# Seven block products for the gate and value columns of a SwiGLU layer, with one of four weight sums on GpSimd

## The edit

Of the 22 pairs of a layer the first two stay as they were (stage `first`). The other 20 are taken with the seven products of the Winograd form of Strassen's scheme: the 1024 x (gate 128, value 128) weights of a pair are a 2 x 2 grid of blocks of 512 x 128, the activations a 2 x 2 grid of 512 x 260. A product is 4 chunks x 3 terms, 12 matmuls of 260 columns, so a pair has 84. The four activation sums are made once a layer, in `first`. Four weight sums are made for each pair: two in one VectorE operation (T1 and T3, 1024 columns), T2 by VectorE, and T4 by GpSimd, in place in `w_raw`. The partial results are added in PSUM, with copies (`snap`) by ScalarE in between. `w_h` and `w_l` are a ring of seven blocks of 512 columns, one for each product. The hidden columns are now done in three parts (8, 8 and 6 tiles), each followed by its share of `w_out`. The diff, cut to its core:

```diff
-FA, FB = 12, 10
+PARTS = dict(a=(0, 8), b=(8, 8), c=(16, 6))
+LEAD = 2
-SLOT = 12 * P
+SLOT = DC * P
+Q = SLOT // 2
+RING = 7 * Q
...
+BLOCK = dict(P1=0, P2=1, P5=2, P7=3, P6=4, P4=5, P3=6)
...
-        w_h = sb("w_h", [P, 2, SLOT], F32R)
-        w_l = sb("w_l", [P, 2, SLOT], F32R)
+        w_h = sb("w_h", [P, RING], F32R)
+        w_l = sb("w_l", [P, RING], F32R)
... SyncE, loads of the unit four ahead
+                        if kind_of(stage) != "fast":
                             sp.wait_ge(*unit_mark("w_lo", stage, i, k))
+                        elif k == 0:
+                            sp.wait_ge(*at("t4", 1))
+                            sp.wait_ge(*at("g1_lo", 1))
+                        else:
+                            sp.wait_ge(*at("g2_lo", 1))
+                        load(sp, *then)
... GpSimd
+            def whole_sums(stage, n):
+                for p in range(n):
+                    at, k = marks.here(stage, p), slot_of(stage, p, 0)
+                    pool.wait_ge(*at("t2", 1))
+                    G.tensor_tensor(w_raw[:, k + 1, 0:Q], tsum[:, 2 * Q:3 * Q], w_raw[:, k, Q:2 * Q], ALU.add
+                                    ).then_inc(S["t4"], 1)
... ScalarE, fast stage
+                for p in range(n):
+                    at = marks.here(stage, p)
+                    if p:
+                        snap(p - 1, 3, "P7")
+                        group_hi(stage, p, 3)
+                    snap(p, 1, "P1")
+                    act.wait_ge(*marks.product(stage, p, "P2"))
+                    if p < n - 1:
+                        group_hi(stage, p + 1, 1)
...
+                    if p:
+                        silu_late(p - 1)
+                    act.wait_ge(*at("c11", 1))
+                    act.wait_ge(*at("h_raw", -1))
+                    C.activation(sil[:, p % 2, 0:HALF], c11_t[:, p % 2], ACT.Silu).then_inc(S["sil0"], 1)
+                    if p:
+                        act.wait_ge(*marks.product(stage, p - 1, "P3"))
+                    group_hi(stage, p, 2)
+                    snap(p, 2, "P6")
+                    if p:
+                        h_hi(p - 1)
... VectorE
+            def pair_sums(stage, p):
+                at, n = marks.here(stage, p), slot_of(stage, p, 0)
+                dve.wait_ge(*arrived(stage, p, 0))
+                dve.wait_ge(*arrived(stage, p, 1))
+                if p:
+                    dve.wait_ge(*at("g3_lo", 0))
...
+                V.tensor_tensor(tsum[:, 0:2 * Q].rearrange("p (a b) -> p a b", a=2), ends, shared, ALU.add
+                                ).then_inc(S["t13"], 1)
+                dve.wait_ge(*at("t13", 1))
+                dve.wait_ge(*at("t4", 0))
+                V.tensor_tensor(tsum[:, 2 * Q:3 * Q], tsum[:, 0:Q], w_raw[:, n + 1, Q:2 * Q], ALU.add).then_inc(S["t2"], 1)
+
+            def group_lo(stage, p, g):
+                src = w_raw[:, slot_of(stage, p, g // 2), :] if g != 3 else tsum
+                dve.wait_ge(*marks.here(stage, p)(f"g{g}_hi", 1))
+                a, e = {1: (0, 2), 3: (2, 5), 2: (5, 7)}[g]
...
+                V.tensor_tensor(w_l[:, a * Q:e * Q], src[:, 0:(e - a) * Q], w_h[:, a * Q:e * Q].bitcast(F32), ALU.subtract
+                                ).then_inc(S[f"g{g}_lo"], 1)
... VectorE, fast stage
+                for p in range(n):
+                    at = marks.here(stage, p)
+                    if p:
+                        late_up(p - 1)
+                    if p >= 2:
+                        hidden_lo(p - 2)
+                    if p:
+                        group_lo(stage, p, 3)
...
+                    V.tensor_tensor(c11_t[:, p % 2], ps[:, 4 * (p % 2) + 1, 0:HALF], snaps[:, p % 2, 0], ALU.add
+                                    ).then_inc(S["c11"], 1)
+                    if p < n - 1:
+                        pair_sums(stage, p + 1)
+                        group_lo(stage, p + 1, 1)
+                    else:
+                        split_lo(dve, "down" + stage[4:], 0, 0)
+                    if p:
+                        early_up(p - 1)
+                        hidden(p - 1)
+                    group_lo(stage, p, 2)
... TensorE, fast stage (in order: P1, P2, P4 and P3 of the pair before, P6, P5, P7)
+                def product(p, name, bank, fresh):
+                    hi, lo = rows[name]
+                    out = ps[:, 4 * (p % 2) + bank, 0:HALF]
+                    for c in range(4):
+                        a = BLOCK[name] * Q + c * P
+                        wh, wl = w_h[:, a:a + P], w_l[:, a:a + P]
+                        M.matmul(out, wh, hi[:, c], start=fresh and c == 0, stop=False, skip_group_check=True)
+                        M.matmul(out, wh, lo[:, c], start=False, stop=False, skip_group_check=True)
+                        mm = M.matmul(out, wl, hi[:, c], start=False, stop=c == 3, skip_group_check=True)
+                    mm.then_inc(S["prod"], 1)
```

More of the change, by code:

```diff
@@ L68 @@
         STAGES += [(f"idx{_l}", 1, 4), (f"q{_l}", 1, 8), (f"kv{_l}", AH // 2, 4), (f"past{_l}", 1, 0), (f"proj{_l}", 1, 8)]
-    STAGES += [(f"norm{_l}a", 1, 0), (f"up{_l}a", FA // 2, 4), (f"down{_l}a", 1, 8),
-               (f"up{_l}b", FB // 2, 4), (f"down{_l}b", 1, 8), (f"norm{_l}b", 1, 0)]
+    STAGES += [(f"norm{_l}a", 1, 0), (f"first{_l}", 1, 2 * LEAD)]
+    for _part, (_, _n) in PARTS.items():
+        STAGES += [(f"fast{_l}{_part}", _n - LEAD if _part == "a" else _n, 2), (f"down{_l}{_part}", 1, 8)]
+    STAGES += [(f"norm{_l}b", 1, 0)]
 STAGES += [("end", 1, 0)]
@@ L126, in kind_of @@
         return "norm"
-    if name[:-1] in ("up", "down"):
-        return name[:-1] + "_" + name[-1]
+    if name[:-1] == "fast":
+        return "fast"
+    if name[:-1] == "down":
+        return "down_" + name[-1]
     return name
@@ L170, in here, with place, plain, product @@
         return at
+    def place(self, stage, i, k):
+        return RET_PLACE[i, k] if kind_of(stage) == "ret" else i * self.where[stage][1] + k
     def unit(self, stage, i, k):
-        if kind_of(stage) == "ret":
-            return self.unit0[stage] + RET_PLACE[i, k]
-        return i * self.where[stage][1] + (self.unit0[stage] + k)
+        return self.unit0[stage] + self.place(stage, i, k)
+    def plain(self, stage, i, k):
+        return self.plain0[stage] + self.place(stage, i, k)
     def slot(self, stage, i, k):
-        return self.unit(stage, i, k) % 4 if kind_of(stage) == "ret" else (self.unit0[stage] + k) % 4
+        return self.unit(stage, i, k) % 4
+    def product(self, stage, p, name):
+        before = 5 + 7 * (p - 1) if p else 0
+        if name in LATE:
+            last = p == self.where[stage][0] - 1
+            return self.sem["prod"], self.first[stage][SHARED["prod"]] + 5 + 7 * p + LATE.index(name) + (1 if last else 3)
+        if name in ("P1", "P2"):
+            return self.sem["prod"], self.first[stage][SHARED["prod"]] + before + int(name[1])
+        return self.sem["prod"], self.first[stage][SHARED["prod"]] + before + (4 if p else 2) + ("P6", "P5", "P7").index(name) + 1
     def next_unit(self, stage, i, k, ahead):
@@ L191, in next_unit @@
         while k >= units and kind_of(stage) != "ret":
-            if isinstance(i, int) and i == passes - 1:
+            if i == passes - 1:
                 at = names.index(stage) + 1
@@ L202, in next_unit @@
         return stage, i, k
[L205 to L212, removed]
+LATE = ("P4", "P3")
+BLOCK = dict(P1=0, P2=1, P5=2, P7=3, P6=4, P4=5, P3=6)
 POOL_OPS = [9, 20, 33, 41]
@@ L286, in view @@
             return buf[:, start:start + a * b].rearrange("p (a b) -> p a b", a=a)
-        h_h, h_l = view(rr, 0, FA, T), view(rr, FA * T, FA, T)
+        h_h, h_l = view(rr, 0, DC, T), view(rr, DC * T, DC, T)
+        s_h, s_l = ([view(rr, at + j * 4 * HALF, 4, HALF) for j in range(3)] + [part[:, 0:4, HALF:T]]
+                    for at, part in ((8320, x_h), (11440, x_l)))
+        s_f = wf[:, 6240:10400].rearrange("p (s c t) -> p s c t", s=4, c=4)
+        tsum = wf[:, 10400:10400 + 3 * Q]
+        snaps = wf[:, 0:6 * HALF].rearrange("p (q s t) -> p q s t", q=2, s=3)
+        up_t = wf[:, 6 * HALF:10 * HALF].rearrange("p (q t) -> p q t", q=2)
+        c11_t = wf[:, 10 * HALF:12 * HALF].rearrange("p (q t) -> p q t", q=2)
         sil, h_raw = view(wf, 4160, 2, T), view(wf, 5200, 2, T)
@@ L471, in split_next @@
             then = marks.next_unit(stage, i, k, 2)
-            if then:
+            if then and kind_of(then[0]) != "fast":
                 if which is split_hi:
@@ L582, in _ @@
                     continue
-                for i in (range(n) if kind_of(stage) == "kv" else passes(sp, n)) if units else ():
+                for i in range(n):
+                    at = marks.here(stage, i)
                     for k in range(units):
                         then = marks.next_unit(stage, i, k, 4)
-                        if then:
+                        if then is None:
+                            continue
+                        if kind_of(stage) != "fast":
```

(193 more changed lines are left out.)

160 lines of the change are left out of this document (117 added, 43 removed).

## The program it belongs to

```python
def swiglu(x, w_in, w_out):
    a, u = jnp.split(x @ w_in, 2, axis=-1)
    return (jax.nn.silu(a) * u) @ w_out

for i in range(DEPTH):
    ...
    xp = deepnorm_residual(xp, swiglu(xp, ffn_w_in[i], ffn_w_out[i]), ln_g[i, 1], ln_b[i, 1])
    xs = deepnorm_residual(xs, swiglu(xs, ffn_w_in[i], ffn_w_out[i]), ln_g[i, 1], ln_b[i, 1])
```

## Where the time went without the edit

| | before |
|---|---|
| median of three runs | 3237.12 us |
| span of the profiled execution | 3234.2 us |
| TensorE matmuls | 3090.1 us busy, 96% |
| VectorE | 1547.7 us, 48% |
| ScalarE | 1030.0 us, 32% |
| GpSimd | 209.3 us, 6% |
| granted TensorE clock, mean | 0.972 |
| chain that ended last | TensorE 90%, VectorE 6%, ScalarE 3% |

### Profiler output for the unedited kernel

One profiled execution on the slowest core, in us unless ns is written; L12 is line 12 of the kernel. 1 busy time (PEld: TensorE's weight loads), 2 busy tenths in 40 slices (PEclk: granted clock), 3 DMA queues, 4 the chain that ended last, 5 costly groups with the idle time before them and its releaser, 6 DMA issues.

```text
span 3234.2 us, 55487 instructions
## 1 busy us (share of the span) xinstructions
PE 3090.1 (96%) x23615; PEld 2917.0 (90%) x23615; DVE 1547.7 (48%) x2394; ACT 1030.0 (32%) x1437; POOL 209.3 (6%) x342
## 2 busy tenths in 40 slices
PE   8999998999996999998898899999999999899998
PEld 7898896999996999997798799999989989699998
DVE  4555555432347332357886443234554555633234
ACT  3333332431224322233343143122523333332222
POOL 0111101000000000001002000000021011000000
PEclk9999998999997999999998999999999999899999
DMA  6344334232321332322223323232344443323231
GB/s 149 134 128 159 128 115 137 72 111 73 95 74 49 91 106 78 101 62 65 55 71 104 106 72 108 75 94 82 95 157 130 138 134 115 114 85 110 73 99 52
DMA packets 492390, 323.16 MB, mean 100 GB/s; under 512 B 29211, under 2 KB 468763, under 8 KB 492186
## 3 DMA queue, kind: packets, MB, share of 16 engines
q1 hardware_dynamic: 465394, 230.14, 25.1%
q0 software_dynamic: 26800, 90.18, 7.9%
HBM read 275.90 MB, written 44.82 MB: 99 GB/s over the span
## 4 chain that ended last, share of the span: by engine, by line
PE 90%; DVE 6%; ACT 3%; issue 2%; DMA 0%; POOL 0%; DVEq 0%; SPq 0%; ACTq 0%; POOLq 0%
PE ps L488 73%; PE ps L1950 2%; PE ps L538 2%; PE ps L539 2%; PE ps L540 2%; PE ps L519 2%; PE ps L2082 2%; DVE wf L1866 1%; PE ps L2072 1%; ACT w_h L459 1%; DVE wf L1914 1%; PE ps L2486 1%; PE ps L2419 0%; PE ps L2191 0%; PE ps L2073 0%
## 5 line engine op out<-in xcount | busy, mean ns | idle before, releaser
L488 PE MATMUL ps<-x_h,w_h 128*128 128x260 f32 x4576 | 934.3, 285 | 9.7 <-DVE w_l L465 7.5
L488 PE MATMUL ps<-x_h,w_l 128*128 128x260 f32 x4576 | 924.0, 284 | 0.0
L465 DVE TENSOR_TENSOR w_l<-w_raw,w_h 128x1024 fp32r<-128x1024 f32 (+3 forms) x440 | 527.9, 1200 | 824.8 <-ACT w_h L459 824.1
L488 PE MATMUL ps<-x_l,w_h 128*128 128x260 f32 x4576 | 922.4, 283 | 0.0
L459 ACT ACTIVATE w_h<-w_raw 128x1024 fp32r<-128x1024 f32 (+3 forms) x440 | 456.0, 1037 | 904.4 <-PE ps L488 874.3
L488 PEld LDWEIGHTS ps<-x_h,w_h 128*128 128x128 f32 x4576 | 708.5, 189 | 32.3 <-issue 23.7
L488 PEld LDWEIGHTS ps<-x_h,w_l 128*128 128x128 f32 x4576 | 707.5, 189 | 0.0
L488 PEld LDWEIGHTS ps<-x_l,w_h 128*128 128x128 f32 x4576 | 706.5, 189 | 0.0
L488 PE MATMUL ps<-rr,w_h 128*128 128x260 f32 x3968 | 639.1, 283 | 2.2 <-DVE w_l L465 1.1
L488 PEld LDWEIGHTS ps<-rr,w_h 128*128 128x128 f32 x3968 | 543.4, 188 | 4.1 <-issue 3.0
L488 PE MATMUL ps<-rr,w_l 128*128 128x260 f32 x1984 | 399.4, 283 | 0.0
(11 more groups left out here) (293 smaller groups left out, 2780.3 us busy)
## 6 DMA issues: line engine op xcount, KB each, us to landing
w_raw<-in_ffn_w_in SPq DMA_DIRECT2D x176, 512.0 KB, 3.7
w_raw<-in_ret_w_in SPq DMA_DIRECT2D x96, 512.0 KB, 3.9
out<-wf POOLq DMA_DIRECT2D x72, 512.0 KB, 3.3
wf<-in_state_ret POOLq DMA_DIRECT2D x64, 512.0 KB, 5.8
w_raw<-in_ffn_w_out SPq DMA_DIRECT2D x32, 768.0 KB, 4.9
w_raw<-in_ffn_w_out SPq DMA_DIRECT2D x32, 640.0 KB, 4.6
w_raw<-in_ret_w_out SPq DMA_DIRECT2D x64, 256.0 KB, 2.9
w_raw<-in_dsa_w_in SPq DMA_DIRECT2D x27, 512.0 KB, 3.8
```

The costliest lines, as they stand in the source:

```text
L465: V.tensor_tensor(whole(stage, k, w_l[:, n % 2, 0:m]), landed(stage, k, n, m), whole(stage, k, w_h[:, n % 2, 0:m].bitcast(F32)), ALU.subtr ...
L488: mm = M.matmul(ps[:, 2 * (n % 2) + b, 0:HALF], lhs[:, c, :], rhs[:, c, cols], start=(c == 0 and term == 0), stop=(c == cs - 1 and term == 2))
```

## A guess before measuring

The prediction took TensorE to bound the kernel where the change acts. From 3237 us it took 82 us for the 80 pairs and added 16 us for stage handovers, giving 3171; it predicted 3170 us, range 3128 to 3212.

## Measured

Change in run time: -3.0%.

The kernel takes 3139.35 us (median of four runs, 3136.1 to 3144.97) beside 3236.99 us before (now four runs): ratio 0.9699, interval 0.9685 to 0.9713, so 97.6 us or 3.0% faster. The profiled executions, 3234.2 and 3139.3 us long, differ by 94.9 us, and the terms in the part on the prediction add up to that.

A forecast was written before the change was run, and what follows sets the result against it.

The forecast's parts named there:

- The gross gain: Feed-forward matmuls on TensorE: 84 of 260 columns for 96, 10.09 us a pair for 11.53, 115 us over 80 pairs.
- VectorE's load: VectorE's work in a changed pair: 8.8 us where it was 3.8, fitting below TensorE's 10.09 us.
- The loop through the load: Last split frees a weight slot, load lands in 3.7 us, sums, splits and adds take 5.5: some 9.5 us with handovers.
- make a pair last about 10.5 us: In the 80 changed pairs, load loop and GpSimd add together set about 10.5 us a pair, leaving 82 us gained.
- GpSimd's add holds VectorE: The GpSimd add of a weight sum may hold VectorE back for 0.7 to 1.2 us in a changed pair.
- Stage ends: Three fast stages a layer each fill and drain once: about 1.3 us each for handovers, 16 us in all.
- The forecast's way to a slower kernel: GpSimd add over 2 us, VectorE standing still on the load's loop: 12 us a pair, kernel 3290 us; slower given 0.04.

## Afterwards

### Why the prediction was right in direction and range, and where it was too small

The main cause of the outcome is the number of matmuls. The change takes 12 of 96 matmuls out of each of 80 gate/value pairs, on the engine that sets the time. Put back, as one product formed twice with everything else of the change kept, they brought the kernel from 3139.35 to 3238.26 us (3236.78 before on that chip).

- **The gross gain.** The prediction priced a pair at 10.09 us for 11.53, 115 us in all, from the pace of the unbroken chain. That held: free-running pairs followed each other after 10.03 us, which makes it 120 us.
- **VectorE's load.** It gave VectorE 8.8 us a pair in seven block products, less than TensorE's time. That held: in the trace after, VectorE has that work (1.23 us for 1024 columns, 1.76 for 1536, 0.42 for 260) and idles about 1 us a pair for the weight load.
- **The loop through the load.** It named a loop: the last split of a pair frees a slot, the load follows, then sums and splits up to the next last split. That was right: the chain of waits after runs through it, at 10.25 and 10.37 us in two turns. With half of that load left out the 12 stages of block products went from 827.7 to 816.9 us, with all of VectorE's work kept.
- **The step that failed: "make a pair last about 10.5 us", so 33 us lost over 80 pairs.** The term was mis-sized; the loop costs 11 us. A turn came out near the forecast by two misses of opposite sign: the load took 4.1 us (median) where 3.7 was priced, and GpSimd's add holds VectorE for 0.3 us a pair on average (520 columns take 1.01 us, and 0.70 without the add), at most 0.45, and not 0.7 to 1.2, because much of it lies beside an operation that reads PSUM and is not held. What failed is that such a turn was taken to set every pair. In stages of 6 to 8 pairs a turn that is 0.2 to 0.3 us longer than TensorE's 10.03 us first uses up the lead by which VectorE has a pair's first split ready, and 32 of 56 steady pairs ran at 10.03 to 10.04 us. What TensorE waits for is a late load that this lead no longer covers: all but 0.3 of its 8 us of waits ahead of a pair's first product follow eleven loads of 4.76 to 5.73 us, where the other 45 took 3.9 to 4.5. With the add cut to one column the kernel took 3129.76 us and the stages 816.6, though three loads still took 5.2 to 5.5 us. So either cure, half the load or no hold, brings back the whole 11 us; the two are not prices to be added.
- **Stage ends.** It charged 1.3 us for each of 12 stages, 16 us, an estimate for which it named no row. With one column of the add left, where no pair waited for the loop, the stages took 816.6 us, 14 more than 80 pairs of 10.03 us: 0.63 us of waiting at each end and 0.8 in the first stage of a layer, 11 together, and 3 for slower matmuls behind these waits and at the starts.

So of 120 us some 25 came back (11 of the loop, 14 of the ends), where 49 of 115 were forecast. That leaves 95 us, and the profiled span fell by 94.9; by the medians it is 97.6 us for the 66 forecast.

The forecast's way to a slower kernel was a GpSimd add of over 2 us with VectorE standing still through it. The first half came true and the second did not: the add took 2.1 us on average and held VectorE for 0.3. With that sum on VectorE the kernel takes 3151.13 us, with one column of it left 3129.76 us: on GpSimd it costs about 10 us, on VectorE about 21.

The Trainium skill, SBUF — State Buffer, section "Who interferes with whom", says that a VectorE instruction with two SBUF inputs contends with a GpSimd one that reads SBUF, and one with at most one SBUF input, leaving its 2-port perf modes aside, does not. The trace agrees: beside the add, the product of two SBUF operands took 1.14 us for 0.70, while the 260-column operation that reads PSUM and one SBUF operand stayed at 0.42 us.

### What to carry to other kernels

When a change lowers the work of the limiting engine, look for loops in which a buffer is freed, loaded and used again, and compare a turn with the new period; a turn that is a few per cent longer costs only what the pipeline's lead does not cover, here nearly all of it behind the few loads that landed late. Work given to GpSimd is not free for VectorE, but what it costs depends on which VectorE operations lie beside it. Moving one operation ahead in an engine's fixed order moves every wait behind it: here the move that shortened the load's loop closed a longer one through ScalarE and made the kernel 42 us slower (3181.8 for 3139.35 us).

### What the runs showed of the hardware

The GpSimd add of 512 columns shows 1.29 us where VectorE is idle beside it and 2.20 as a rule, when it starts just behind a 1024-column split on VectorE; with one column it shows 0.19 and 1.10. The difference, 0.91 us at either size, goes with the split ahead of it and not with the size of the add. The same add held VectorE for 0.44 us when a PSUM operation followed the split, and for 1.0 us when a second split of two SBUF operands followed at once. A load of 512 KB landed 4.1 us after its issue (median of the kernel after), one of 256 KB after 3.1 us (with half the load left out).
